# Merged decode stage: the scoring event moved behind the gate tile within its slot

**Trace summary.** The page is one execution under the profiler, slowest core; times in us unless marked ns, Lnnn a source line. Parts: engine busy times, 40 slices in busy tenths (PEclk is TensorE's granted clock), DMA queues, the critical chain, the costliest instruction groups (busy, mean ns, idle before and its releaser), DMA issues.

```text
span 1908.8 us, 38064 instructions
## 1 busy us (share of the span) xinstructions
PE 1681.4 (88%) x14552; PEld 1371.5 (72%) x14552; DVE 707.4 (37%) x1751; ACT 599.8 (31%) x1393; POOL 680.1 (36%) x971
## 2 busy tenths in 40 slices
PE   4899698999899998999989779796879878789798
PEld 3677465788799998999977557574657646568587
DVE  4321266322272223622154433343344243358511
ACT  3321265422163222622152332333233233212200
POOL 3654311256443555345472310212121210266420
PEclk8999899999899998999989889798899988889899
DMA  4147400465515565265325757868678676655232
GB/s 150 45 153 266 156 24 21 159 214 186 186 42 197 208 219 186 58 229 193 106 77 186 256 189 241 265 230 283 210 265 259 230 264 230 199 172 195 92 120 83
DMA packets 164252, 336.24 MB, mean 176 GB/s; under 512 B 29873, under 2 KB 50738, under 8 KB 162674
## 3 DMA queue, kind: packets, MB, share of 16 engines
q1 hardware_dynamic: 142514, 212.86, 34.3%
q10 hardware_dynamic: 21568, 121.04, 18.0%
HBM read 294.05 MB, written 127.07 MB: 221 GB/s over the span
## 4 chain that ended last, share of the span: by engine, by line
PE 76%; issue 6%; DMA 5%; POOL 5%; DVE 3%; ACT 2%; SPq 2%; ACTq 0%; DVEq 0%; POOLq 0%
PE ps L1809 16%; PE ps L1810 15%; PE ps L1811 15%; PE ps L2004 4%; PE ps L1948 4%; DMA raw<-in_w_in 3%; PE ps L1899 3%; PE ps L1968 3%; PE ps L2046 3%; POOL w_lo L876 2%; PE ps L1955 2%; PE ps L1807 2%; PE ps L1808 2%; PE ps L2029 2%; PE ps L1920 1%
## 5 line engine op out<-in xcount | busy, mean ns | idle before, releaser
L1809 PE MATMUL ps<-w_hi,hT 128*128 128x512 f32 x1168 | 487.6, 417 | 27.9 <-issue 14.0
L1810 PE MATMUL ps<-w_lo,hT 128*128 128x512 f32 x1168 | 471.8, 404 | 0.0
L1811 PE MATMUL ps<-w_hi,hT 128*128 128x512 f32 x1168 | 471.6, 404 | 0.0
L876 POOL TENSOR_TENSOR w_lo<-raw,w_hi 128x512 fp32r<-128x512 f32 x145 | 185.6, 1288 | 436.0 <-ACT w_hi L1065 435.8
L1809 PEld LDWEIGHTS ps<-w_hi,hT 128*128 128x128 f32 x1168 | 275.1, 236 | 67.3 <-issue 18.3
L1811 PEld LDWEIGHTS ps<-w_hi,hT 128*128 128x128 f32 x1168 | 274.5, 235 | 37.6
L1810 PEld LDWEIGHTS ps<-w_lo,hT 128*128 128x128 f32 x1168 | 275.4, 236 | 33.2
L1546 DVE STREAM_TRANSPOSE k_in<-k_in 128x512 f32<-128x512 f32 x232 | 151.2, 689 | 129.2 <-DMA k_in<-in_cache_b_kv 69.8
L1065 ACT ACTIVATE w_hi<-raw 128x512 fp32r<-128x512 f32 x153 | 95.4, 630 | 266.5 <-DMA raw<-in_w_in 246.9
L969 POOL COPY q_rep<-qTs 32x96 f32<-32x96 f32 (+1 forms) x256 | 59.3, 232 | 212.9 <-issue 115.3
L856 POOL TENSOR_TENSOR rs<-ss,half_pow 128x8 f32<-128x8 f32 (+3 forms) x81 | 127.0, 1568 | 6.7
(11 more groups left out here) (217 smaller groups left out, 2583.7 us busy)
## 6 DMA issues: line engine op xcount, KB each, us to landing
out<-in_cache_a_kv ACTq DMA_DIRECT2D x32, 2040.0 KB, 9.3
k_in<-in_cache_b_kv SPq DMA_DIRECT2D x128, 256.0 KB, 4.0
v_in<-in_cache_b_kv SPq DMA_DIRECT2D x128, 256.0 KB, 4.8
raw<-in_w_in SPq DMA_DIRECT2D x104, 256.0 KB, 4.0
k_in<-in_cache_a_kv SPq DMA_DIRECT2D x104, 256.0 KB, 5.9
v_in<-in_cache_a_kv SPq DMA_DIRECT2D x104, 256.0 KB, 4.3
out<-in_cache_a_kv ACTq DMA_DIRECT2D x8, 2016.0 KB, 9.5
raw<-in_w_in ACTq DMA_DIRECT2D x40, 256.0 KB, 5.7
```

Source lines behind the costliest of these rows:

```text
L876: pool.tensor_tensor(lo, raw[:, q % 4, :], hi.bitcast(F32), ALU.subtract).then_inc(lo_done, 1)
L1809: pe.matmul(z, hi, wh, start=first, stop=False)
L1810: pe.matmul(z, hi, wl, start=False, stop=False)
L1811: return pe.matmul(z, lo, wh, start=False, stop=last)
```

**Timings so far.**

| | before |
|---|---|
| median of 3 | 1908.26 us |
| lowest, highest | 1905.12, 1911.16 us |
| the profiled execution's own time | 1910.81 us |
| its span | 1908.8 us |
| granted TensorE clock, mean | 0.938 of full speed |
| TensorE matmul busy | 1681.4 us (88%) |
| TensorE weight load busy | 1371.5 us (72%) |
| VectorE, ScalarE, GpSimd busy | 707.4, 599.8, 680.1 us |
| DMA moved | 336.24 MB, mean 176 GB/s |

**Task.**

```python
h = rms_norm(x, norm_g).astype(x.dtype)
z = jnp.einsum('bsd,de->bse', h, w_in)
qa, ka, va, ga, qb, kb, vb, gb, ma, mb = jnp.split(z, offs, axis=-1)
...
# sample, branch A: three windows over the cached keys, softmax, values
scores = jnp.einsum('bthd,btshd->bhts', q, kg) * (d ** -0.5)
p, lse = softmax_with_lse(scores + bias[None], valid[None, None])
out = jnp.einsum('bhts,btshd->bthd', p, vg)
# sample, branch B: paged cache of 2048 rows, two softmax maps
scores = jnp.einsum('bqhcd,bkhcd->bhcqk', q, k) * (d ** -0.5)
a = p[:, :, 0] - lam * p[:, :, 1]
o_b = jnp.einsum('bhqk,bkhe->bqhe', a, v)
...
ya = (o_a.reshape(b, s, A_WIDTH) * jax.nn.silu(ga.astype(f32))).astype(x.dtype)
m = jax.nn.sigmoid(ma.astype(f32)) * pa + jax.nn.sigmoid(mb.astype(f32)) * pb
```

**Change tried.** In TensorE's walk through a slot, the gate tile now comes right after the first transposes of probabilities, and the scoring event and the sum follow it; before, scoring and sum came first. Slots without a gate tile and even slots without `scored` and `summed` run as before. The other engines' orders are untouched: ScalarE and VectorE still take up their work of a slot in the order that they had.

```diff
                 for pb, p in mine[:1]:
                     probs(pb, p)
+                for m in gates_at(gg):
+                    gate(m)
                 if gg < N_GROUPS and n % 2:
                     scored(gg // 2)
                 if b and n in (1, 5):
                     summed(b - 1, n // 5)
-                for m in gates_at(gg):
-                    gate(m)
                 for pb, p in mine[1:]:
                     probs(pb, p)
                 for pb, p in mine:
```

**Outcome.** New time over old: 1.0093, so slower.

| | before | changed |
|---|---|---|
| median (executions) | 1906.69 us (4) | 1925.85 us (4) |
| lowest, highest | 1904.25, 1911.16 us | 1922.26, 1929.90 us |
| ratio, 95% interval | | 1.0093 [1.0064, 1.0122] |
| the profiled execution's time, its span | 1910.81, 1908.8 us | 1922.42, 1920.4 us |

What follows compares the result with a forecast made beforehand. The prediction took TensorE to bound the merged stage. It added 6 us for slots 29 and 41 and 3 us for slots 15, 23, 39 and 47, +9 us on 1908, for 1917 us, range 1901 to 1926.

Steps and rivals of the forecast that it cites:

- TensorE's work stays and only its waits change: Merged stage: TensorE bounds; only the order inside gated odd slots changes, giving it no work and taking none, only altering waits.
- keys gain nothing: Key loads already wait for the value matmuls at the slot's end; waits for keys before the scoring are about 1 us.
- The two slots at block ends: Slots 29 and 41: sum comes behind gate tile and scoring, weight splits start later; 3 us each, together +6 us.
- The four batch-end slots: Slots 15, 23, 39, 47: ScalarE needs 8.7 us, TensorE 7.3; waits 1.4 us four times, +6 us, counted as +3.
- The way to the other side: Unexplained "issue" waits inside the scoring go in five gated slots, 5 x 3.6 = 18 us, ending at 1899 us; faster 0.15.

**Why the prediction was right in direction and place, and too small.**

The main cause: the changed kernel is slower because ScalarE takes up its work in the program's order, and in six of 21 slots that hold both scoring and a gate tile the new order makes it late with the copy of probabilities that TensorE waits for. In two slots (29 and 41, the end of a weight block) the small sum matmul now comes behind the gate tile and scoring, and ScalarE's weight splits stand behind the copy of that sum; in four slots (15, 23, 39 and 47, where the scoring ends a batch) the exponentials of branch B now come behind the gate tile, and the gate tile's table load and sigmoid then stand between them and the copy. With the old order put back in these six slots alone, the merged stage, from its first gate matmul to its last value matmul, took 624.3 us, against 640.5 us in the changed kernel and 623.0 us before, and the ratio to the kernel before was 0.9972, against 1.0093 and 1.0054 in two measurements of the changed kernel.

The forecast was +9 us, 1917 us, in a range of 1901 to 1926; 1925.85 us lies 0.15 us inside its end. The two places and the mechanism there were right, one term was too small and one was missing, and that the time stayed in the range owes something to luck. Step by step:

- That TensorE's work stays and only its waits change: right. In the stage its busy time went from 513.0 to 511.6 us, while the time in which it was not busy grew from 110.0 to 128.9 us. The waits for the two kinds of copies grew by 7.6 us (the large copies, behind the weight splits among them) and 8.4 us (the small copies at a batch's end); 17.5 us is the growth of the stage between the two profiles.
- That keys gain nothing, since their loads wait for the value matmuls at the slot's end anyway: no loss on the keys' side was seen. Fifteen slots with the later scoring left in place cost nothing in time (0.9972); the one gain is a wait of 1.34 us for a key transpose that went in the changed kernel.
- The two slots at block ends, priced at 3 us each: right place, slightly small. The waits grew from 9.80 to 13.08 us and from 8.31 to 12.86 us, 3.3 and 4.6 us, 7.8 together instead of 6. That the sum is the link was shown by moving it alone ahead of the gate tile: the waits fell to 8.28 and 2.96 us with the scoring still behind the gate tile.
- The four batch-end slots, priced at 1.4 us each, of which half might be hidden, +3 us in all: this is the term that was mis-sized. The waits measured 1.95, 2.47, 2.00 and 1.95 us, 8.4 us together, and nothing hid any of them. ScalarE's side of the sum was right, 6.35 + 1.28 + 0.60 + 0.5 = 8.7 us from the end of scoring, plus a weight split of 0.62 us in one slot. TensorE was ready somewhat sooner than the 7.3 us forecast: in slot 24 at 1245.77 - 2.47 = 1243.3, which is 6.9 us after the scoring. Halving the sum for "may be hidden" rested on no row, and no trace shows anything that absorbed it.
- What the sum left out, first: in the ten slots with a gate tile and a sum, the value matmuls now follow the sum directly and start 0.40 us late each time, 4.0 us in all, put at nothing. With the sum moved ahead of the gate tile these waits went from 5.2 us in all to 0.5. What they are is open.
- What the sum left out, second: after the wait of 2.47 us the granted clock was 0.50 over the gate tile that followed, and the stretch between two copies took 15.5 us instead of 12.3, of which 2.2 us is more busy time. With the sigmoid taken ahead of the exponentials on ScalarE and TensorE's program untouched, the four waits went, this stretch was back at a clock of 1.00, and the kernel took 1913.22 us against 1924.29 for the changed kernel beside it. Over the whole stage the clock cost nothing net, as the busy time did not grow.
- The way to the other side, that the unexplained waits inside the scoring go and give 18 us: they did not. They are 41.3 us in total before and 40.1 us after.

The longer copy waits, 7.6 and 8.4 us in total, and the 4.0 us behind the sums make 20.0 us. All other waits together fell by 0.9 us and the busy time by 1.4 us, which leaves, to 0.2 us, the 17.5 us of the stage. The medians forecast at +9 us came out at +19 us in one measurement and +13 in the other.

The Trainium skill, "ScalarE: Activation LUTs", section "What ACT_TABLE_LOAD costs", gives about 1283 ns for the load and about 1380 ns more for a drain at each switch of sets. The first agrees with the 1.28 us in the trace; the second is not seen here: in the changed kernel the weight split ahead of one load ended at 1243.37, the load started at 1243.38 and the sigmoid behind it at 1244.68. The measurement decides, and the price of the switch in this chain is 1.3 us.

What stays open: whether the new order in the other 15 slots gains something. With the six put back the times say 5 us faster than before, the one trace 1.3 us slower over the stage. Also the size at the block ends has wide limits by time alone: with slots 29 and 41 put back the kernel took 1923.11 us, and its ratio, 1.0054, is that of the changed kernel's second measurement; the trace (41.3 us instead of 48.5 in waits for the large probability copies) and the step from four to six slots put back (1914.65 to 1907.21 us) show it.

**What to carry to other kernels.**

When work is reordered on the busiest engine, list for each helper engine what it takes up in order behind the moved piece. A small result, such as the sum here, which TensorE works out in 0.4 us, can hold up a list of weight splits that takes 12 us from its first to its last and through it the busy engine itself; try moving it ahead alone. Such a loss can also be mended on the helper: taking the sigmoid ahead of the exponentials in four slots removed their four waits and 10 us without touching the busy engine. Price each wait in full unless a row shows what would absorb it, look at what the clock does after it, and look at which two kinds of matmul become neighbours on the busy engine.

**What the runs showed of the hardware that was not expected.**

- A wait of only 2.5 us on TensorE was followed by a gate tile at half the granted clock (0.50 between 1246 and 1252 us), in both profiles of the changed kernel, and the stretch around it took 3.2 us longer. Two more runs have the same wait: with the old order in slots 29 and 41 alone, and with the sum alone moved ahead, it was 2.48 and 2.47 us, and the granted clock of the next 6 us was 0.72 in both. In the four profiles without this wait the clock there was 1.00. Behind the three waits of about 2 us at the other batch ends of the first profile the mean granted clock of the next 6 us was 0.72, 1.00 and 1.00.
- Value matmuls that directly follow the small sum matmul start 0.40 us after it has ended, a gate matmul there does not wait: 3 such waits in the kernel before, 13 in the changed one. With the sum ahead of the gate tile one unexplained wait before value matmuls is left, of 0.5 us.
- The waits of TensorE inside the scoring that nothing in the profile explains are nearly constant in sum, 36.5 to 41.3 us in all eight profiles, though they sit at other matmuls when the order changes. What they wait for was not found.
